# First half of the output projections as pairs of 64-row products in the two row halves of the array

### What does this kernel compute?

```python
h_mem = cross_attention(q_mem, mem, w_kv_mem[i])
y = jnp.concatenate([h_loc, h_mem], axis=-1) @ w_out[i]      # (512 x 1024) @ (1024 x 1024), float32
x = layer_norm(ALPHA * x + y, ln1_g[i], ln1_b[i])
m = grouped_moe(x.reshape(nb * seq, d), router_w, router_b, w_gate[i], w_up[i], w_down[i])
```

### What does the change do?

Each of the three products of a step (k, t) becomes two, one over contraction rows 0 to 63 in the lower row half of the array and one over rows 64 to 127 in the upper. Both add into the same bank. The steps run in one list of 32; in turn j the lower half works on step j and the upper half on step j - 2, their products alternating. The upper half begins a step when the lower half's products for it are done (`lower_done`), and the lower half returns to a bank when the upper half's products for the step before on that bank are done (`upper_done`). The second half is as before.

```diff
+            lower_done, upper_done = s("lower"), s("upper")
...
+                def half_product(step, i, r):
+
+                    (k, t), rows = step, slice(64 * r, 64 * r + 64)
+                    (w_hi, w_lo), (h_hi, h_lo) = ((a[rows, k, :] for a in w_half[0]), (a[rows, k, t * P:(t + 1) * P] for a in h_half))
+                    a, b = ((h_hi, w_hi), (h_lo, w_hi), (h_hi, w_lo))[i]
+                    return nc.tensor.matmul(bank[t][:, :], a, b, start=(k == 0 and i == 0 and r == 0),
+                                            stop=(k == KT - 1 and i == 2 and r == 1))
...
-                for k in range(KT):
-                    pe.wait_ge(lo_ready, k + 1)
-                    for t in range(TT):
-                        last = project(bank[t], 0, t, k)
-                        if k == KT - 1:
-                            last.then_inc(a_done, 1)
+                steps = [(k, t) for k in range(KT) for t in range(TT)]
+                LAG = 2
+                for j in range(len(steps) + LAG):
+                    if j < len(steps) and steps[j][1] == 0:
+                        pe.wait_ge(lo_ready, steps[j][0] + 1)
+                    for i in range(3):
+                        if j < len(steps):
+                            if i == 0 and j >= TT:
+                                pe.wait_ge(upper_done, j - TT + 1)
+                            ins = half_product(steps[j], i, 0)
+                            if i == 2:
+                                ins.then_inc(lower_done, 1)
+                        if j >= LAG:
+                            if i == 0:
+                                pe.wait_ge(lower_done, j - LAG + 1)
+                            last = half_product(steps[j - LAG], i, 1)
+                    if j >= LAG:
+                        last.then_inc(a_done if steps[j - LAG][0] == KT - 1 else upper_done, 1)
```

### Where does the old version spend its time?

The page is one execution under the profiler, slowest core; times in us unless marked ns, Lnnn a source line. Parts: engine busy times, 40 slices in busy tenths (PEclk is TensorE's granted clock), DMA queues, the critical chain, the costliest instruction groups (busy, mean ns, idle before and its releaser), DMA issues. The chain is left out here.

```text
span 1448.8 us, 16172 instructions
## 1 busy us (share of the span) xinstructions
PE 1343.1 (93%) x6590; PEld 717.4 (50%) x6590; DVE 504.5 (35%) x1042; ACT 294.2 (20%) x512; POOL 39.1 (3%) x64
## 2 busy tenths in 40 slices
PE   6999999999999899889899997899999999989885
PEld 5878783333333333334687886684333333333331
DVE  3256582122122122122634258583122122122121
ACT  3232240011011011011443135441011011010111
POOL 1000000000000000000000000000000000000000
PEclk9999999999999999999999999899999999999998
DMA  9320859999999999998231102859999999999994
GB/s 367 160 88 1 343 204 416 429 426 427 427 427 427 427 426 428 428 428 353 77 116 62 55 1 97 326 205 416 429 426 427 427 426 427 427 426 428 428 427 175
DMA packets 39628, 465.85 MB, mean 322 GB/s; under 512 B 6400, under 2 KB 6528, under 8 KB 12160
## 3 DMA queue, kind: packets, MB, share of 16 engines
q1 hardware_dynamic: 34656, 455.33, 75.0%
q0 software_dynamic: 4608, 8.40, 1.5%
q10 hardware_dynamic: 288, 1.05, 0.2%
HBM read 460.55 MB, written 12.58 MB: 327 GB/s over the span
## 5 line engine op out<-in xcount | busy, mean ns | idle before, releaser
L1104 PE MATMUL bank<-ring,xT 128*64 128x512 f32 x2048 | 460.6, 596 | 45.5 <-DMA ring<-in_w_pack 45.3
L1104 PEld LDWEIGHTS bank<-ring,xT 128*64 128x64 f32 x2048 | 149.3, 137 | 312.3 <-issue 312.0
L1143 PE MATMUL bank<-ring,pad 128*64 128x512 f32 x1024 | 237.7, 606 | 7.1 <-DVE pad L1331 3.2
L1321 DVE COPY xT<-bank 128x512 f32<-128x512 f32 x60 | 41.5, 691 | 443.7 <-PE bank L1090 443.7
L1143 PEld LDWEIGHTS bank<-ring,pad 128*64 128x64 f32 x1024 | 69.2, 138 | 165.7 <-issue 151.3
L1239 ACT ACTIVATE pad<-bank 128x256 f32<-128x256 f32 x64 | 24.5, 383 | 461.1 <-PE bank L1104 461.1
L1245 ACT COPY pad<-bank 128x512 f32<-128x512 f32 x64 | 37.5, 585 | 346.3 <-PE bank L1143 346.3
L1331 DVE COPY pad<-bank 128x256 f32<-128x256 f32 x64 | 27.0, 423 | 179.7 <-PE bank L1118 179.7
L1090 PEld LDWEIGHTS bank<-x_sb 128*128 128x128 f32 x480 | 58.1, 191 | 49.0 <-issue 46.2
L451 PE MATMUL bank<-x_half_hi,w_half_hi 128*128 128x512 f32 x160 | 63.8, 399 | 11.6 <-DVE x_half_lo L509 11.6
L1160 PE MATMUL bank<-pad,x_sb 64*128 64x512 f32 x256 | 72.3, 641 | 1.4 <-ACT pad L1245 1.4
(11 more groups left out here) (283 smaller groups left out, 1433.6 us busy)
## 6 DMA issues: line engine op xcount, KB each, us to landing
ring<-in_w_pack SPq DMA_DIRECT2D x190, 2048.0 KB, 35.6
ring<-in_mlstm_w_in SPq DMA_DIRECT2D x6, 2048.0 KB, 7.3
ring<-in_conv_slabs SPq DMA_DIRECT2D x6, 1536.0 KB, 10.4
ring<-in_w_out SPq DMA_DIRECT2D x2, 4096.0 KB, 12.3
ring<-in_w_kv_mem SPq DMA_DIRECT2D x2, 2048.0 KB, 26.2
ring<-in_w_pack SPq DMA_DIRECT2D x4, 1024.0 KB, 41.0
x_rows<-x_sb SPq DMA_DIRECT2D x6, 512.0 KB, 2.6
ring<-in_xT SPq DMA_DIRECT2D x4, 512.0 KB, 8.3
```

What stands on the lines that cost most here:

```text
L1104: last = nc.tensor.matmul(GU_BANK[e % 2][64 * f:64 * f + 64, :], xgT[e // 2 % 2][:, 4 * h + c, 64 * (e % 2):64 * (e % 2) + 64], gu[:, c, f ...
L1143: last = nc.tensor.matmul(Y_BANK[e % 2][64 * n:64 * n + 64, :], hidT[e % 2][:, c, 64 * f:64 * f + 64], dn[:, f, c, 512 * n:512 * n + 512], ...
L1321: V.tensor_copy(xgT[q % 2][:, 4 * h:4 * h + 4, :], o[:, :].rearrange("p (c r) -> p c r", c=4)).then_inc(xcopied, 1)
```

### How long did it take before?

| | |
|---|---|
| median of 3 runs | 1448.38 us |
| span of the profiled execution | 1448.8 us |
| PE busy | 1343.1 us (93%) |
| DVE busy | 504.5 us (35%) |
| ACT busy | 294.2 us (20%) |
| mean DMA rate | 322 GB/s |
| L649 on PE, all 384 products of both halves and layers | 53.4 + 51.1 + 50.9 us |
| the chain that ended last: PE L649 | 3% of the span |
| the chain that ended last: weight loads into the ring | 17% of the span |

### Did it help?

Run time stayed within half a per cent, up by 0.21%.

The kernel with the change takes 1451.10 us (median of 20 runs, 1448.22 to 1453.02) against 1447.92 us before (20 runs, 1445.85 to 1449.87). The ratio is 1.0021, 95% interval 1.0015 to 1.0027: slower by 3.0 us, between 2.2 and 3.9.

What follows compares the result with a forecast made beforehand. TensorE was taken to set the stretch; 1.4 us of lag and 0.2 us of entering and leaving a layer, 2 x 1.6 = 3.2 us, plus something for missed slots, gave 1452.5 us, 8 times in 10 between 1448 and 1465.

Steps and rivals of the forecast that it cites:

- Slower by over 0.2%: Whole kernel: the outcome that the change makes it slower by over 0.2%, given a chance of 0.60.
- A pair takes the slot of one product: First half of the output projection: two 64-row products overlap and take one 128-row product's 0.227 us, no arithmetic saved.
- The lag costs six slots a layer, 1.4 us each time: First half of the output projection: one row half works alone at start and end, 102 slots instead of 96, 1.4 us a layer.
- Entering and leaving the split array costs 0.2 us a layer: Output projection, into and out of the split first half: an estimated 0.2 us more a layer.
- The waits between the halves are met: First half of the output projection: waits between row halves look back a group (0.68 us) or more and should be met.
- A delay there reaches the end whole, twice: End of the output projection's first half: a delay there reaches the kernel's end whole, twice; 2 x 1.6 = 3.2 us.
- The gap between starts could vanish, and the time with it: First half of the output projection: split products might lose the gap between starts, 0.213 us each, leaving 1448.4 us.
- Something more for pairs that miss their slot: First half of the output projection: an unsized addition for pairs missing their slot, on top of 3.2 us, giving 1452.5 us.

### Why was the prediction right?

The forecast was 1452.5 us, some 4 us slower; measured were 1451.10 us, 3.0 us slower (2.2 to 3.9). Slower by over 0.2%, which the forecast held the likeliest, is not settled: the interval is 0.15 to 0.27%. The main cause of the slowdown: splitting the products saved nothing, since a pair of 64-row products takes the 0.227 us of the one 128-row product it replaces, and the upper row half's lag of two groups behind the lower one adds slots in which one half works alone at that same price. With the lag taken out and the pairs kept, the kernel took 0.9995 of the time before (0.9986 to 1.0004); with the lag, 1.0021.

- *A pair takes the slot of one product.* Right. In the steady stretch two products start every 0.225 to 0.23 us. The Trainium skill, page "TensorE: Matmul & The Clock Gate", section "Part 3: Packing small matmuls — row/col tiling", says that matmuls in different row groups run at the same time, some 4 ns apart; the trace agrees on the concurrency (without the lag, 192 half products in 22.00 us). The forecast drew this from a row pair of the combine step, four records in 1.06 us, and took some 0.46 us for a record that has its part of the array to itself. That yardstick holds: in the kernel before, two such records on the whole array and the product behind them took from 172.20 to 173.29 us, so some 0.43 us a record (an estimate, with 0.23 us for the product).
- *The lag costs six slots a layer, 1.4 us each time.* Right. The six lone products at the end start at 173.07 to 174.21 us, 0.23 us apart. Amplified, it holds: with a lag of ten groups in place of two, 30 upper-half products alone took 6.89 us at full clock, and with the idle half kept busy on data that nothing reads the first half of layer 0 took 28.79 us (21.88 + 30 x 0.227 = 28.7).
- *Entering and leaving the split array costs 0.2 us a layer.* Right. Without the lag the first half of layer 0 took 0.12 us more than before, and the matmuls that follow it, on the whole array, lost another 0.1 us: from the first product of the half to the second product of the next half 23.19 us (151.13 to 174.32) against 22.97 before (150.32 to 173.29). Nearly all of it lies at the leaving. The Trainium skill, page "TensorEngine Tiling (Array Packing)", section "Key Properties", says that a change of tiling mode drains the engine; the trace shows a step there, and not whether a drain makes it.
- *The waits between the halves are met.* Right: in the profile of layer 0 the only wait of PE is the same 1.6 us as before, and the products follow one another without a gap.
- *A delay there reaches the end whole, twice.* Borne out within the error. In the kernel before, repeated products that added 5.45 us to the first half of layer 0 alone cost 4.8 us (3.0 to 6.4), 4.86 us added to layer 1 cost 4.5 us (3.0 to 6.1); and the 13.3 us that the filled lag of ten added in both together cost 13.3 (10.9 to 15.6).
- *The gap between starts could vanish, and the time with it.* It didn't: the pairs start no closer than the whole products did.
- *Something more for pairs that miss their slot* took the sum from 1451.6 to 1452.5 us. That step was not needed: the lag and the leaving alone are 2 x (6 x 0.227 + 0.2) = 3.1 us, and 3.0 us (2.2 to 3.9) were measured.

What the prediction did not have is the clock. In the profiled run of the change it fell to half for 3.4 us in layer 0 (1.6 us lost). A kernel whose upper half catches up after every eighth step starts the half the same way, and its profile shows no fall in layer 0. The clock is not what made the change slower on average: over its 20 runs the mean granted clock was 0.9873, and 0.9870 over the 43 runs of the kernel before that were taken with the experiments. A fall of 3.4 us in every run would take 0.0012 off; the difference is +0.0003, between -0.0005 and +0.0012, so at most some 0.7 us of the 3.0 can be the clock's (an estimate, 0.0005 of 1448 us). A fall in some of the runs is not excluded.

### What carries over to other kernels?

Row halves can be worth using where products have only 64 rows to contract, since two of them shared a slot here; no run tried that. Where 128 rows are there, a pair moves the same columns at the same pace, and all that remains is what the split adds. If halves must stay off each other's bank, stagger them by turning the order of the tiles round (each starts on another tile) rather than by a lag: a rotation has no beginning and no end to pay for (ratio 0.9995 here, against 1.0021 with the lag). And an experiment that amplifies a cost has to be read in the trace before its time is believed: letting the upper half catch up four times instead of once was to add 10.9 us and added 3.9, because the engine ran most of the products that were to be alone side by side.

### What did the runs show of the hardware that was not expected?

The granted clock differed with how much of the array was in use, though products followed one another without a gap in both cases. With the lag raised from two groups to ten, so that 30 lower-half products come first in the program (27 were alone in the trace), the clock fell to half 2.2 us into them in layer 0; in layer 1 it was at half from the start of the half and did not rise in 11.7 us of lone products (922.01 to 933.70 us). In both layers full clock returned only after pairs had begun. With the other half filled by products that nothing reads, same slots, the clock of layer 0 stayed at full, in layer 1 it rose 4.3 us into the half, and the first halves went from 33.49 to 28.79 and from 35.95 to 30.81 us. But upper-half products alone, behind a long stretch of pairs, kept full clock for 6.9 us in both layers. Whether that is the stretch before them or the half they use, no run tells apart.

Products of the two row halves also did not need to alternate in the program to run together: where the upper half caught up after every eighth step, products of the one half were followed by products of the other, and the timeline shows them side by side. The change does it too. Its program has six lower-half products ahead of the first upper-half one, but in layer 1 the first upper-half product started beside the fourth:

```profile
912.15 0.62 PE L658 MATMUL bank<-w_out_half_hi,heads_half_lo 64*128 64x512 f32 x1
912.58 0.62 PE L658 MATMUL bank<-w_out_half_lo,heads_half_hi 64*128 64x512 f32 x1
913.00 1.04 PE L658 MATMUL bank<-w_out_half_hi,heads_half_hi 64*128 64x512 f32 x2
```

So an upper-half product overtook lower-half ones that stand before it in the program. It gained nothing here: the six upper-half products at the end were still alone (935.21 to 936.34 us).
